# A new order of TensorE's work in the expert loop of a two-layer hybrid encoder

## The chip, the cores and the metric

The kernel runs on one core of a Trainium2 chip. The metric is the time of one execution on the device in microseconds (us), the median over several runs. A core has five engines with instruction streams of their own (TensorE, VectorE, ScalarE, GpSimd, SyncE, in the profile PE, DVE, ACT, POOL, SP) and 16 DMA engines that move data between HBM and SBUF. The profile lists TensorE's weight loads apart from its matmuls, as PEld. Engines wait for each other by semaphores.

## What is computed

A trunk of two layers on 512 tokens of 1024 features, all in float32. Each layer has a mixer (three kinds of attention and a convolution) and a mixture of experts. Only the experts are touched here:

```
lg = xt @ w_rg;  grp = argmax(lg)                 # 4 groups
le = xt @ w_re[grp];  top_v, top_i = top_k(le, 2) # 2 of 8 experts in the group
gates = p_grp * softmax(top_v)
eid = grp * 8 + top_i                             # 32 experts in all
...
def run(args):                                    # the tokens xe of one expert
    hdn = silu(xe @ w_gate[e_i]) * (xe @ w_up[e_i])
    return hdn @ w_down[e_i]
```

An expert has three matrices, gate and up (1024 x 512) and down (512 x 1024), 2.1 MB each. 512 tokens with two experts each make 1024 rows for 32 experts, 32 rows for one on the average.

## The kernel before

Each layer first computes the mixer and the router, and then goes through all 32 experts in a fixed order. Each engine has its part of that loop, written out by hand; the parts meet at semaphores that count how often a PSUM bank was filled (`filled[b]`, by TensorE) and emptied (`drained[b]`, by VectorE or ScalarE).

An expert e goes through these steps:

- GpSimd gathers the expert's token rows from HBM into one of two buffers `xg` (`gather`, L1005, an indirect DMA). It waits until TensorE has turned the tokens that lay in that buffer.
- TensorE turns them (`turn_tokens`, L1387, 8 transposes, banks 3 and 4). ScalarE (L1686) and VectorE (L733, `expert_tokens`) copy them, scaled, into the single buffer `xgT`.
- TensorE multiplies by gate and up (`gate_up`, 8 pairs of matmuls of logic, banks 0 and 1). A narrow expert has up to 64 tokens, and the two products of a pair run side by side in two halves of the array (L1409); a wide one has up to 128, and they follow one another (L1407). In the profile each product is two instructions.
- ScalarE takes the silu of gate (L1694), VectorE multiplies it with up (`expert_hidden`, L744) into the single buffer `hid`: the product rows.
- TensorE turns the product rows (`turn_hidden`, L1440, bank 2). ScalarE copies them to SBUF (L1700).
- TensorE multiplies by down (`down`, banks 5 and 6). VectorE scales the result into one of two buffers (`expert_rows`, L752 and L754), and GpSimd scatters it to HBM (`scatter`, L1015).

TensorE's loop is unrolled over `TURN` = 10 experts. Its order for an expert k is: turn of k's product rows, down of k, gate and up of k+1, tokens of k+2. After the loop come turn of 30, gate and up of 31, down of 30, turn of 31, down of 31.

SyncE loads the weights. There are 10 buffers of one matrix each (`NBUF`); matrix m goes to the buffer of matrix m - 10, each in two halves. The order is gate, up, down of every expert (at the end: gate and up of 30, gate and up of 31, down of 30, down of 31). The first 10 are loaded while the mixer and the router still compute; of the others the first half waits until the first half of the old matrix has been used, and the second half until all of it has:

```
old = m - NBUF
c, e = old % 3, old // 3
sp.wait_ge(down_half if c == 2 else gate_up_half, TURN * it + (NE * l + e + 1))
load_half(m, TURN * it + m // 3, 0)
sp.wait_ge(filled[b], TURN * it + (expert_bank(l, b) + e + 1))
load_half(m, TURN * it + m // 3, 1)
```

SyncE works these off in order, so a load that has to wait holds up those behind it. Matrix 12 of the count from 0 (the 13th, gate of expert 4) takes the place of down of expert 0, and so on: gate of e waits for down of e - 4, up of e for gate of e - 3, down of e for up of e - 3.

After the experts of a layer, the scattered rows are read back and added to the residual stream; the next layer, or the final norm, follows.

Of the kernel before, what the change touches and what calls it, by code (L numbers as in the profile page):

```python
# [32 lines left out]
NE = NG * EPG  # L33
# [84 lines left out]
def ada_at(l, step):  # L118

    return ADA_STEPS.index(step) if step in ADA_STEPS else None  # L120
# [22 lines left out]
TURN = NBUF  # L143
# [156 lines left out]
def program(nc, a):  # L300
    bank_of = plan_banks()
    ctx = ExitStack()
    with ctx:  # L303
# [237 lines left out]
        def wide_words(eng, l):  # L541

            eng.wait_ge(over_ready, l + 1)
            return [eng.value_load(wide[l][0:1, j:j + 1], min_val=0, max_val=2 ** HE - 1) for j in range(2)]

        def by_width(eng, words, it, j, body):

            with eng.If(((words[j] >> it) & 1) > 0):
                body(P)
            with eng.Else():  # L550
                body(HALF)
# [18 lines left out]
        def expert_bank(l, b):  # L570
            return bank_of[(l, "exp", b)][1]
# [150 lines left out]
        def experts_dve(dve, l):  # L722
            def at(b, e):
                return e + expert_bank(l, b)

            def expert_tokens(e, j):

                dve.wait_ge(filled[4], at(4, e) + 1)
                if not isinstance(e, int) or e >= 1:
                    dve.wait_ge(filled[1], at(1, e))  # L730
                for q in range(4):
                    k = 4 + q
                    last = dve.tensor_scalar(xgT[:, k, :], ps[:, 4, P * q:P * q + P], modc[:, 3, k:k + 1],  # L733
                                             modc[:, 2, k:k + 1], ALU.mult, ALU.add)
                last.then_inc(drained[4], 1)

            def expert_hidden(e, it, j):

                def body(w):
                    dve.wait_ge(filled[1], at(1, e) + 1)  # L740
                    dve.wait_ge(drained[0], at(0, e) + 1)
                    if not isinstance(e, int) or e >= 1:
                        dve.wait_ge(filled[2], at(2, e))
                    dve.tensor_tensor(hid[0:w, :], ps[P - w:P, 1, :], sil[0:w, :], ALU.mult).then_inc(drained[1], 1)  # L744
                by_width(dve, words, it, j, body)

            def expert_rows(e, it, j):
                def body(w):
                    dve.wait_ge(filled[5], at(5, e) + 1)
                    if not isinstance(it, int) or it >= 1 or l:  # L750
                        dve.wait_ge(yrow_out[j], 16 * it + 16 * l * HE)  # L751
                    dve.tensor_tensor(yexp[j][0:w, 0:512], ps[0:w, 5, :], gate[0:w, 1, 0:512], ALU.mult).then_inc(drained[5], 1)  # L752
                    dve.wait_ge(filled[6], at(6, e) + 1)
                    dve.tensor_tensor(yexp[j][0:w, 512:D], ps[P - w:P, 6, :], gate[0:w, 1, 512:D], ALU.mult).then_inc(drained[6], 1)  # L754
                by_width(dve, words, it, j, body)

            words = wide_words(dve, l)
            expert_tokens(0, 0)
            expert_hidden(0, 0, 0)
            expert_tokens(1, 1)  # L760
            expert_rows(0, 0, 0)
            expert_hidden(1, 0, 1)
            expert_tokens(2, 0)
            expert_rows(1, 0, 1)
            expert_hidden(2, 1, 0)
            expert_tokens(3, 1)
            with dve.Fori(1, HE - 1) as it:
                expert_rows(2 * it, it, 0)
                expert_hidden(2 * it + 1, it, 1)
                expert_tokens(2 * it + 2, 0)  # L770
                expert_rows(2 * it + 1, it, 1)
                expert_hidden(2 * it + 2, it + 1, 0)
                expert_tokens(2 * it + 3, 1)
            expert_hidden(NE - 1, HE - 1, 1)
            expert_rows(NE - 2, HE - 1, 0)
            expert_rows(NE - 1, HE - 1, 1)
            with on_overflow(dve, l):
                with dve.Fori(0, NE * (NBLK - 1)) as n:
                    dve.wait_ge(over_pe[l], 4 * n + 1)
                    for q in range(4):  # L780
                        k = 4 + q
                        last = dve.tensor_scalar(xgT[:, k, :], ps[:, 4, P * q:P * q + P], modc[:, 3, k:k + 1],
                                                 modc[:, 2, k:k + 1], ALU.mult, ALU.add)
                    last.then_inc(over_dve[l], 1)
                    dve.wait_ge(over_act[l], 3 * n + 2)
                    dve.tensor_tensor(hid, ps[:, 1, :], sil, ALU.mult).then_inc(over_dve[l], 1)
                    dve.wait_ge(over_pe[l], 4 * n + 4)
                    dve.tensor_tensor(yexp[0], ps[:, 5:7, :].rearrange("p b n -> p (b n)"), gate[:, 1, :], ALU.mult).then_inc(over_dve[l], 1)
# [143 lines left out]
        def _(pool):  # L932
# [11 lines left out]
            for l in range(DEPTH):  # L944
# [20 lines left out]
                for hp in range(2):  # L965
                    await_drained(pool, (l, "score", LAST_U["DA"[hp]], 1))
                    for h in range(2):
                        for up in range(2):
                            n = rows_b * GRID_W
# [4 lines left out]
                    for h in range(2):  # L974
                        n = rows_b * GRID_W
# [22 lines left out]
                def gather(e):  # L998

                    def body(w):  # L1000
                        if e == 0:
                            pool.wait_ge(gidx_ready, l + 1)
                        if e >= 2:
                            pool.wait_ge(filled[4], expert_bank(l, 4) + e - 1)
                        pool.indirect_dma_start(xg[e % 2][0:w, :], None, xn2_d[l],  # L1005
                                                bass.IndirectOffsetOnAxis(ap=gidx[0:w, e:e + 1], axis=0),
                                                bounds_check=last_token, oob_is_err=False).then_inc(xg_in[e % 2], 16)
                    by_width(pool, words, e // 2, e % 2, body)
# [8 lines left out]
                            .then_inc(yrow_out[e % 2], 16)  # L1017
                    by_width(pool, words, e // 2, e % 2, body)

                for e in range(2):  # L1020
                    gather(e)
                for e in range(NE):
                    if e + 2 < NE:
                        gather(e + 2)
                    scatter(e)
                pool.wait_ge(more_ready, l + 1)
                with on_overflow(pool, l):
# [17 lines left out]
        def _(pe):  # L1045
# [73 lines left out]
            for l in range(DEPTH):  # L1119
# [148 lines left out]
                for i in range(NSTEP):  # L1268
# [4 lines left out]
                    if ada_at(l, i - MOD_LAG) is not None:  # L1273
                        n = ada_at(l, i - MOD_LAG)
# [59 lines left out]
                n = TT * NE + NE  # L1334
# [44 lines left out]
                def turn_tokens(q, n):  # L1379
                    e, j = expert(q, n), n % 2  # L1380
                    pe.wait_ge(xg_in[j], 8 * TURN * q + 16 * (l * HE + n // 2 + 1))
                    for half in range(2):
                        b = 3 + half
                        await_bank_free(b, e)
                        for q in range(4):
                            k = 4 * half + q
                            last = pe.transpose(bank_e(b).rearrange("p (a s) -> p a s", a=4)[:, q, :], xg[j][:, k:D:KD], ident)  # L1387
                        last.then_inc(filled[b], 1)
# [46 lines left out]
                def turn_hidden(q, n):  # L1435
                    e, j = expert(q, n), n % 2
                    pe.wait_ge(drained[1], at(1, e) + 1)
                    await_bank_free(2, e)
                    for c in range(KE):
                        last = pe.transpose(ps[:, 2, P * c:P * c + P], hid[:, c:DE:KE], ident)  # L1440
                    last.then_inc(filled[2], 1)

                def down(q, n):
                    e, j = expert(q, n), n % 2
                    weights = weights_of(n, 2)

                    def body(w):
                        pe.wait_ge(drained[2], at(2, e) + 1)
                        for half in range(2):
                            await_bank_free(5 + half, e)  # L1450
                        ends = pair(w, [bank_e(5), bank_e(6)], lambda k: hidT[:, k, :],
                                    lambda c, k: weights[2 * k + c], KE, lambda h: half_arrived(q, n, 2, h), down_half)
                        for c in range(2):
                            ends[c].then_inc(filled[5 + c], 1)
                    by_width(pe, words, TURN // 2 * q + n // 2, j, body)
# [4 lines left out]
                    idle_products(2, 1)  # L1460
                gate_up(0, 0)
                turn_tokens(0, 1)
                with pe.Fori(0, NE // TURN) as q:
                    for n in range(TURN):
                        turn_hidden(q, n)
                        down(q, n)
                        gate_up(q, n + 1)
                        turn_tokens(q, n + 2)
                turn_hidden(NE // TURN, 0)
                gate_up(NE // TURN, 1)  # L1470
                down(NE // TURN, 0)
                turn_hidden(NE // TURN, 1)
# [666 lines left out]
```

## Time and profile before

| | |
|---|---|
| runs | 1800.71 us median of 3 (1795.8 to 1801.16) |
| profiled execution | 1799.69 us, its span 1797.9 us |
| PE busy | 1584.6 us, 88% of the span |
| PEld busy | 763.9 us, 42% |
| DVE busy | 694.6 us, 39% |
| ACT busy | 435.6 us, 24% |
| POOL busy | 195.2 us, 11% |
| HBM read, written | 520.99 MB, 23.86 MB |
| TensorE's mean granted clock | 0.970 of 2.4 GHz |

The span goes from the first to the last instruction of the program; the execution's own time has some microseconds around it. Busy times are unions of an engine's instructions; a share of the span mixes stages with different limits. The first expert stage lies at about 406 to 896 us of the span, the second at about 1281 to 1770.

### The profile page before, as it was taken

What the parts mean: (1) busy time and instruction counts of PE and PEld (TensorE: products, weight loads), DVE (VectorE), ACT (ScalarE), POOL (GpSimd) and SP (SyncE); (2) the same over time, 40 slices, a digit from 0 to 9 for tenths busy, and PEclk for the clock granted to TensorE, in tenths of its full rate; (3) what the DMA queues carried; (4) which work ended last, traced back from release to release, by engine and by line L of the source; (5) the groups of instructions that cost most, each with busy time, mean ns of one, the idle gap of its engine ahead of it and who ended that gap; (6) DMA issues with size and microseconds to landing.
All of it is one profiled execution on the core that took longest, in us unless ns stands there. A gap on an engine that the chain in (4) does not pass through costs nothing. (4 is left out here: it accounts for less than half of the span.)

```text
span 1797.9 us, 22391 instructions
## 1 busy us (share of the span) xinstructions
PE 1584.6 (88%) x7494; PEld 763.9 (42%) x7494; DVE 694.6 (39%) x1436; ACT 435.6 (24%) x989; POOL 195.2 (11%) x200
## 2 busy tenths in 40 slices
PE   5999998998998998877889999999899979878883
PEld 2455655453333343333345555455433334323331
DVE  1677576352222112222256855743522222212124
ACT  2111467112111112111121016741211111211112
POOL 0000022111111011110000002111110101101010
PEclk8999999989999999999999999999999989999997
DMA  9625533179999999999982365213899999999994
GB/s 361 233 71 196 202 115 112 50 297 400 406 398 405 408 403 398 410 408 415 374 303 94 107 220 198 79 48 108 308 404 399 399 411 403 405 414 405 395 408 187
DMA packets 124295, 528.50 MB, mean 294 GB/s; under 512 B 17184, under 2 KB 23328, under 8 KB 77568
## 3 DMA queue, kind: packets, MB, share of 16 engines
q1 hardware_dynamic: 106704, 491.50, 69.7%
q0 software_dynamic: 12480, 24.51, 4.3%
q10 hardware_dynamic: 4976, 10.55, 1.6%
q8 instruction: 102, 1.67, 0.4%
q14 instruction: 33, 0.27, 0.0%
HBM read 520.99 MB, written 23.86 MB: 303 GB/s over the span
## 5 line engine op out<-in xcount | busy, mean ns | idle before, releaser
L1409 PE MATMUL ps<-ring,arena 128*64 128x512 f32 x1696 | 479.2, 608 | 57.0 <-ACT arena L1700 27.9
L1409 PEld LDWEIGHTS ps<-ring,arena 128*64 128x64 f32 x1696 | 154.3, 140 | 287.8 <-issue 275.9
L1050 PE MATMUL ps<-ring,hT 128*128 128x512 f32 (+1 forms) x768 | 254.4, 486 | 2.2 <-DMA ring<-in_w_in 1.3
L1694 ACT ACTIVATE arena<-ps 128x512 f32<-128x512 f32 x64 | 38.2, 597 | 765.6 <-PE ps L1409 714.6
L744 DVE TENSOR_TENSOR arena<-ps,arena 64x512 f32<-64x512 f32 (+1 forms) x64 | 44.4, 693 | 463.0 <-ACT arena L1694 384.3
L1050 PEld LDWEIGHTS ps<-ring,hT 128*128 128x128 f32 x768 | 144.2, 190 | 101.8 <-issue 90.7
L752 DVE TENSOR_TENSOR arena<-ps,gate 64x512 f32<-64x512 f32 (+1 forms) x64 | 43.7, 683 | 289.9 <-PE ps L1409 269.7
L1015 POOL DMA_INDIRECT yexp_d<-arena,masks x64 | 59.5, 930 | 847.3 <-DVE arena L754 768.4
L1409 PE MATMUL ps<-home,arena 128*64 128x512 f32 x320 | 124.7, 609 | 15.8 <-ACT arena L1700 5.1
L1409 PE MATMUL ps<-hT,arena 128*64 128x512 f32 x304 | 113.5, 595 | 9.2 <-ACT arena L1700 5.4
L1263 PE MATMUL ps<-ring,hT 128*128 128x512 f32 x256 | 112.5, 595 | 0.0
L1409 PE MATMUL ps<-work,arena 128*64 128x512 f32 x288 | 106.5, 595 | 6.6 <-ACT arena L1700 5.1
L1686 ACT ACTIVATE arena<-ps,modc 128x128 f32<-128x128 f32 x256 | 96.5, 457 | 37.0 <-PE ps L1387 31.4
L1409 PE MATMUL ps<-arena 128*64 128x512 f32 x200 | 81.9, 620 | 11.2 <-ACT arena L1700 5.5
L1832 DVE SCALAR_TENSOR_TENSOR work<-z,small,work 128x512 f32<-128x512 f32 x120 | 90.0, 751 | 3.9
L733 DVE TENSOR_SCALAR arena<-ps,modc 128x128 f32<-128x128 f32 x256 | 87.5, 404 | 5.5 <-PE ps L1387 1.8
L1387 PEld LDWEIGHTS ps<-cst,arena 128*128 128x128 f32 x512 | 62.2, 194 | 51.7 <-issue 51.7
L1440 PE MATMUL ps<-cst,arena 128*128 128x128 f32 x256 | 48.6, 313 | 31.6 <-DVE arena L744 20.1
L1387 PE MATMUL ps<-cst,arena 128*128 128x128 f32 x512 | 73.7, 287 | 2.4 <-DVEq L1798 2.4
L1205 PE MATMUL ps<-arena 64*128 64x512 f32 (+1 forms) x256 | 72.7, 647 | 0.0
L1263 PEld LDWEIGHTS ps<-ring,hT 128*128 128x128 f32 x256 | 47.8, 190 | 57.1 <-issue 57.1
L1005 POOL DMA_INDIRECT arena<-xn_d,masks x64 | 63.0, 984 | 39.3 <-issue 18.4
(224 smaller groups left out, 1744.6 us busy)
## 6 DMA issues: line engine op xcount, KB each, us to landing
ring<-in_w_exp_down SPq DMA_DIRECT2D x78, 1024.0 KB
ring<-in_w_exp_gate SPq DMA_DIRECT2D x76, 1024.0 KB
ring<-in_w_exp_up SPq DMA_DIRECT2D x76, 1024.0 KB
ring<-in_w_ada SPq DMA_DIRECT2D x24, 2048.0 KB, 10.8
ring<-in_w_in SPq DMA_DIRECT2D x8, 2048.0 KB, 22.1
home<-in_w_exp_gate SPq DMA_DIRECT2D x16, 1024.0 KB
hT<-in_w_exp_up SPq DMA_DIRECT2D x14, 1024.0 KB, 23.3
work<-in_w_exp_gate SPq DMA_DIRECT2D x12, 1024.0 KB, 25.7
```

The costliest lines, as they stand in the source:

```text
L733: last = dve.tensor_scalar(xgT[:, k, :], ps[:, 4, P * q:P * q + P], modc[:, 3, k:k + 1], modc[:, 2, k:k + 1], ALU.mult, ALU.add)
L744: dve.tensor_tensor(hid[0:w, :], ps[P - w:P, 1, :], sil[0:w, :], ALU.mult).then_inc(drained[1], 1)
L1005: pool.indirect_dma_start(xg[e % 2][0:w, :], None, xn2_d[l], bass.IndirectOffsetOnAxis(ap=gidx[0:w, e:e + 1], axis=0), bounds_check=last_t ...
L1015: pool.indirect_dma_start(yexp_d[l], bass.IndirectOffsetOnAxis(ap=lst[0:w, e:e + 1], axis=0), yexp[e % 2][0:w, :], None, bounds_check=last ...
L1050: last = pe.matmul(out, lhs(k), rhs(k), start=(k == 0), stop=(k == n - 1))
L1205: fills(pe.matmul(bank(key), qkT[g][p0:p0 + n, hp, P * t:P * t + P], qkT[g][p0:p0 + n, 2 + hp, :], start=True, stop=True, tile_position=(p ...
L1263: last = pe.matmul(bank(key), yT[:, k, P * t:P * t + P], slot(unit)[:, k, :], start=(k == K_OUT[0]), stop=(k == K_OUT[-1]))
L1387: last = pe.transpose(bank_e(b).rearrange("p (a s) -> p a s", a=4)[:, q, :], xg[j][:, k:D:KD], ident)
L1409: last = [pe.matmul(outs[c][HALF * c:HALF * c + HALF, :], lhs(k)[:, 0:HALF], rhs(c, k), start=(k == 0), stop=(k == n - 1), tile_position=( ...
L1440: last = pe.transpose(ps[:, 2, P * c:P * c + P], hid[:, c:DE:KE], ident)
L1686: last = act.activation(xgT[:, q, :], ps[:, 3, P * q:P * q + P], ACT.Identity, scale=modc[:, 3, q:q + 1], bias=modc[:, 2, q:q + 1])
L1832: ins = dve.scalar_tensor_tensor(conv[f], z[:, f, k:k + S], w, conv[f], ALU.mult, ALU.add)
```

## The change

Three engines get another order; no instruction of work is added or removed.

- TensorE: gate and up of k+1, tokens of k+2, down of k, turn of k+1's product rows. The turn of 0 moves ahead of the loop, and the one behind the loop is now its last step.
- VectorE: the rows of k are scaled after the product and the tokens that follow them in TensorE's new order.
- GpSimd: three gathers ahead of the loop in place of two, and in the loop the gather for k+3, not for k+2, ahead of the scatter of k. There are still two buffers `xg`.

ScalarE's and SyncE's programs stay as they are.

```
@@ expert_tokens/expert_rows/expert_hidden on VectorE
             expert_tokens(1, 1)
-            expert_rows(0, 0, 0)
             expert_hidden(1, 0, 1)
             expert_tokens(2, 0)
-            expert_rows(1, 0, 1)
+            expert_rows(0, 0, 0)
             expert_hidden(2, 1, 0)
             expert_tokens(3, 1)
+            expert_rows(1, 0, 1)
             with dve.Fori(1, HE - 1) as it:
-                expert_rows(2 * it, it, 0)
                 expert_hidden(2 * it + 1, it, 1)
                 expert_tokens(2 * it + 2, 0)
-                expert_rows(2 * it + 1, it, 1)
+                expert_rows(2 * it, it, 0)
                 expert_hidden(2 * it + 2, it + 1, 0)
                 expert_tokens(2 * it + 3, 1)
+                expert_rows(2 * it + 1, it, 1)
@@ GpSimd
-                for e in range(2):
+                for e in range(3):
                     gather(e)
                 for e in range(NE):
-                    if e + 2 < NE:
-                        gather(e + 2)
+                    if e + 3 < NE:
+                        gather(e + 3)
                     scatter(e)
@@ TensorE
                 gate_up(0, 0)
                 turn_tokens(0, 1)
+                turn_hidden(0, 0)
                 with pe.Fori(0, NE // TURN) as q:
                     for n in range(TURN):
-                        turn_hidden(q, n)
-                        down(q, n)
                         gate_up(q, n + 1)
                         turn_tokens(q, n + 2)
-                turn_hidden(NE // TURN, 0)
+                        down(q, n)
+                        turn_hidden(q, n + 1)
                 gate_up(NE // TURN, 1)
                 down(NE // TURN, 0)
                 turn_hidden(NE // TURN, 1)
```

## Rows read from the trace of the kernel before

**Rows 1.** The page: DMA share in 40 slices; GpSimd's gathers, median us to landing.

```profile
DMA  9625533179999999999982365213899999999994
...
arena<-xn_d,masks POOLq DMA_INDIRECT x64, 7.4
```

**Rows 2.** Windows in the expert stages: engines' busy us, PE clock, DMA share, GB/s.

```profile
410.00:500.00 90.00, 81.89 (x388) 32.67 (x386) 20.62 (x42) 16.21 (x36) 11.22 (x12) 0.98 1.02 404
...
800.00:880.00 80.00, 63.34 (x304) 26.97 (x302) 18.08 (x39) 14.28 (x33) 8.45 (x9) 1.00 1.01 413
...
1300.00:1400.00 100.00, 92.15 (x400) 38.54 (x397) 22.34 (x46) 17.73 (x40) 13.36 (x14) 1.00 1.02 403
...
1700.00:1750.00 50.00, 40.30 (x186) 15.78 (x184) 10.31 (x21) 8.11 (x18) 4.68 (x5) 0.97 1.01 412
```

**Rows 3.** TensorE's waits, 405 to 900 us: total us, times, longest us.

```profile
PE ps L1409 <- ACT arena L1700: 25.0, 28, 1.1
...
PE ps L1440 <- DVE arena L744: 10.1, 27, 0.7
```

**Rows 4.** Timeline of TensorE, end of layer 0's experts: start us, duration us, what.

```profile
870.32 0.61 PE L1409 MATMUL ps<-home,arena 128*64 128x512 f32 x1 [1.89 <-DMA arena<-in_w_exp_up]
...
877.34 1.16 PE L1387 MATMUL ps<-cst,arena 128*128 128x128 f32 x8
...
880.42 0.61 PE L1409 MATMUL ps<-ring,arena 128*64 128x512 f32 x1 [0.89 <-DMA hT<-in_w_exp_up]
...
887.31 3.63 PE L1409 MATMUL ps<-ring,arena 128*64 128x512 f32 x16
890.88 0.75 PE L1440 MATMUL ps<-cst,arena 128*128 128x128 f32 x4
```

**Rows 5.** Timeline of TensorE, end of layer 1's experts.

```profile
1693.36 8.78 PE L1409 MATMUL ps<-ring,arena 128*64 128x512 f32 x32 [3.31 <-DMA ring<-in_w_exp_up]
...
1726.24 0.61 PE L1409 MATMUL ps<-ring,arena 128*64 128x512 f32 x1 [2.73 <-DMA hT<-in_w_exp_up]
...
1742.48 1.09 PE L1409 MATMUL ps<-home,arena 128*64 128x512 f32 x1 [2.44 <-DMA ring<-in_w_exp_up]
...
1751.04 1.16 PE L1387 MATMUL ps<-cst,arena 128*128 128x128 f32 x8
...
1753.95 10.52 PE L1409 MATMUL ps<-ring,arena 128*64 128x512 f32 x48 [0.70 <-DVE arena L733]
```

**Rows 6.** Timeline of SyncE's loads, start of layer 1's experts.

```profile
1288.97 3.73 SPq L862 DMA_DIRECT2D home<-in_w_exp_up  x2
1292.74 0.91 SPq L862 DMA_DIRECT2D ring<-in_w_exp_down  x2
1297.58 2.07 SPq L862 DMA_DIRECT2D ring<-in_w_exp_gate  x2
```

**Rows 7.** Timeline of TensorE, then of VectorE, start of layer 1's experts.

```profile
1295.61 10.52 PE L1409 MATMUL ps<-ring,arena 128*64 128x512 f32 x48 [0.96 <-ACT arena L1700]
...
1293.80 1.37 DVE L733 TENSOR_SCALAR arena<-ps,modc 128x128 f32<-128x128 f32 x4
```

**Rows 8.** Windows at the start of layer 1's experts, columns as in rows 2.

```profile
1288.00:1290.00 2.00, 2.00 (x12) 0.75 (x10) 0.00 (x0) 0.00 (x0) 0.00 (x0) 1.00 0.22 51
1290.00:1292.00 2.00, 2.00 (x12) 0.69 (x8) 0.00 (x0) 0.00 (x0) 0.00 (x0) 1.00 0.87 274
1290.00:1302.00 12.00, 10.60 (x54) 4.50 (x52) 3.44 (x7) 2.70 (x6) 0.31 (x1) 1.00 0.95 365
```

**Rows 9.** Start of layer 0's experts: load to `work`, a window, VectorE.

```profile
L862 SPq DMA_DIRECT2D work<-in_w_exp_gate x2: 327/380/433, 404.0 to 404.4; - x2
...
DMA to landing us min/median/max: 17.4/17.4/17.4
...
422.00:432.00 10.00, 9.89 (x46) 3.47 (x48) 1.38 (x2) 0.00 (x0) 1.88 (x2) 1.00 1.02 413
...
420.30 1.37 DVE L733 TENSOR_SCALAR arena<-ps,modc 128x128 f32<-128x128 f32 x4
```

More of the change, by code:

```diff
@@ L760, in experts_dve @@
             expert_tokens(1, 1)
-            expert_rows(0, 0, 0)
             expert_hidden(1, 0, 1)
             expert_tokens(2, 0)
-            expert_rows(1, 0, 1)
+            expert_rows(0, 0, 0)
             expert_hidden(2, 1, 0)
             expert_tokens(3, 1)
+            expert_rows(1, 0, 1)
             with dve.Fori(1, HE - 1) as it:
-                expert_rows(2 * it, it, 0)
                 expert_hidden(2 * it + 1, it, 1)
                 expert_tokens(2 * it + 2, 0)
-                expert_rows(2 * it + 1, it, 1)
+                expert_rows(2 * it, it, 0)
                 expert_hidden(2 * it + 2, it + 1, 0)
                 expert_tokens(2 * it + 3, 1)
+                expert_rows(2 * it + 1, it, 1)
             expert_hidden(NE - 1, HE - 1, 1)
@@ L1018, in scatter @@
                     by_width(pool, words, e // 2, e % 2, body)
-                for e in range(2):
+                for e in range(3):
                     gather(e)
                 for e in range(NE):
-                    if e + 2 < NE:
-                        gather(e + 2)
+                    if e + 3 < NE:
+                        gather(e + 3)
                     scatter(e)
@@ L1462, in _ @@
                 turn_tokens(0, 1)
+                turn_hidden(0, 0)
                 with pe.Fori(0, NE // TURN) as q:
                     for n in range(TURN):
-                        turn_hidden(q, n)
-                        down(q, n)
                         gate_up(q, n + 1)
                         turn_tokens(q, n + 2)
-                turn_hidden(NE // TURN, 0)
+                        down(q, n)
+                        turn_hidden(q, n + 1)
                 gate_up(NE // TURN, 1)
```

## The prediction, made before the change was run

> **What bounds the kernel now.** I read the page's slices first, then the windows over the expert stages, then TensorE's waits there, and last the two ends of each stage line by line.
>
> The page's DMA slices [rows 1] show a long block of nines in each half of the span: these are the two expert stages (one a layer). The windows say it sharply [rows 2]: in 410:500, 800:880, 1300:1400 and 1700:1750 the mean busy share of the 16 DMA engines is 1.01 or 1.02, at 403 to 413 GB/s. An expert has three matrices of 2.1 MB, 6.3 MB, so some 15.6 us at 404 GB/s. The transfers alone take 32 x 15.6 = 500 us of a layer, and from the first window to the last they never have a gap (10 of a layer's 96 matrices are loaded ahead of its stage). TensorE is busy 82 of 90 us at the start of layer 0 but only 63 of 80 near its end [rows 2]. The reader is to see a stage in which TensorE looks nearly full and yet doesn't set the pace: the weights do. What TensorE still decides is when the stream can start (a buffer must have been used before it is filled again) and what is left to compute when the last weights are there.
>
> TensorE's waits in layer 0 [rows 3] are what the change aims at: 25.0 us in 28 waits for ScalarE's copy of the turned product rows (L1700), 10.1 us in 27 for VectorE's product (L744). For both layers that is about 70 us. Removed time on an engine that then waits for weights is worth nothing in the middle of the stage.
>
> **What is taken away.** Both waits are covered afterwards. L1700, for which TensorE now waits 0.96 us [rows 7], gets gate and up of k+1 and tokens of k+2 as its cover, 8.2 us. L744 was late by 10.1 / 27 = 0.4 us behind the tokens alone [rows 3], and down comes in between as well, 3.6 us. TensorE's own cost of a narrow expert becomes gate and up 7.02 (870.32 to 877.34), tokens 1.16, down 3.57 (887.31 to 890.88), turn 0.75 [rows 4], together 12.50 us, where the stream gives one expert in about 15.6. So TensorE waits some 3.1 us per expert at the gate of the next one. Credit in the middle: 0, and the cover that makes it 0 is the stream of rows 2.
>
> **First cost: the end of each stage.** The last loads come in the order gate, up of 30, gate, up of 31, down of 30, down of 31. In layer 1 TensorE waits for up of 30 until 1742.48 [rows 5], with down of 29 already done; in layer 0 until 870.32 [rows 4]. From there TensorE's own work sets the end: it waits for no weights in layer 1, and 0.89 us in layer 0. After the change down of 29 stands behind gate and up of 30 and tokens of 31, so it falls into this end. Before, from the start of the tokens of 31 to gate of 31: 877.34 to 880.42 = 3.08 us [rows 4] and 1751.04 to 1753.95 = 2.91 [rows 5]. After: 1.16 + 3.57 + 0.75 = 5.48 us. Cost 2.4 us in layer 0 and 2.6 in layer 1, both on the path through down of 31, its scatter and the rows read back. Bounds 2.0 and 3.0 each.
>
> **Second cost: the start of the stream.** SyncE issues the loads in the fixed order gate, up, down. The first 10 matrices lie in buffers already. The 11th takes gate 0's buffer, the 12th up 0's, the 13th down 0's, and it and the two behind it in SyncE's queue wait for the first half of down 0. Those two need only gate and up 1, which will be done; they queue in vain. In layer 1 today: 11th and 12th are issued at 1288.97 to 1292.74, the 13th at 1297.58 [rows 6], 1.97 us after down 0 starts at 1295.61 [rows 7]. After the change gate 1 starts when its tokens are in SBUF, 1293.80 + 1.37 + 0.1 = 1295.3 (DVE L733) [rows 7]; then 7.02 and 1.16 and 1.97: the 13th goes out at 1305.45, 7.9 us later than now. What does the queue hold meanwhile? Issued at 1288.97, data flow from about 1290.6 (share 0.22 in 1288:1290, 274 GB/s in 1290:1292), and 1290:1302 moves 12 x 365 = 4.38 MB [rows 8]. The two matrices are 4.19 MB, so the queue is empty at 1301.5. The next data come at 1305.45 + 1.6 = 1307.05. Idle: 5.5 us, which no later point gives back, as the stream is full from 1300 to 1750. Bounds 3.5 (queue drains later, data start sooner) and 8 (TensorE a tokens' wait later).
>
> In layer 0 the queue is full when the stage begins: the 10th matrix lands 17.4 us after its issue at 404.37, at 421.8 [rows 9]. The two after it, 4.19 MB at the 413 GB/s of 422:432, last until 432.0. Gate 1 starts at 420.30 + 1.37 + 0.1 = 421.8, and the 13th goes out at 421.8 + 7.02 + 1.16 + 1.97 = 431.95, its data at 433.55. Idle: 1.5 us, bounds 0 and 3.5.
>
> Does it happen again one expert later? In layer 1 the three matrices freed by down 0 carry the stream from 1307.05 to 1322.6. Down 1 starts at 1303.5 + 3.57 + 0.75 + 7.02 + 1.16 = 1316.0, and the load that waits for it goes out at 1318.0, with data at 1319.6. The margin of 3.0 us grows by 3.1 with each narrow expert. No.
>
> **Third cost: TensorE's clock.** After a wait of 3.31 us gate and up took 8.78 instead of 7.0 (1693.36), and after 2.44 us the next matmul took 1.09 us where it else takes 0.61, and the pass until the tokens 8.56 (1742.48 to 1751.04); after 2.73 us the matmul at 1726.24 took its 0.61 [rows 5]. So a fall costs 1.5 to 1.8 us and is about as likely as not; it is hidden except at gate of 30. Layer 1 pays it already. In layer 0 the wait there was 1.89 us with a matmul of 0.61 behind it [rows 4], and becomes 15.6 - 12.5 = 3.1: near to the 3.31, so I take 1.7 us, bounds 0 and 3.4 (both layers).
> The Trainium skill (TensorE: Matmul & The Clock Gate, HAM oscillation) warns of just this order of things: each wait for a transfer between short batches of matmuls sends the engine back to 1.2 GHz, so that every batch starts slow. By that rule both ends pay, by rows 5 one does at least; it would add the 1.7 us that stand above, and rows 5 agree for two waits of three.
>
> **GpSimd and the rest.** A third gather ahead of the loop waits for the tokens of 0 and goes out as gather 2 does today. In the loop gather k+3 waits for tokens of k+1, which TensorE now does before down of k-1, so it goes out right behind scatter k-1, two gate-and-up passes ahead of its use, some 20 us, where a gather lands after 7.4 [rows 1]. Without this part of the change gather k+2 would have one pass of 7 us, and TensorE would wait for it. VectorE's and ScalarE's work is the same in number and order of data. Cost 0.
>
> **Sum.** 2.4 + 1.5 + 1.7 in layer 0, 2.6 + 5.5 in layer 1: 13.7 us. The profiled execution took 1799.7 us in all (span 1797.9), which gives 1813.4. The median of the runs is 1.0 us above it: 1814.4, say 1814. With the bounds (4.0 + 3.5 + 0 and 6.0 + 11.5 + 3.4) 7.5 to 21: 1808 to 1822.
>
> **Rivals.**
> Only the end costs. If the queue of layer 1 held more than 4.19 MB, or SyncE's loads were limited by something else, the start would be hidden and 5.0 us remain: 1806. For it speaks that in layer 0 almost all is covered; against it that 1288:1290 has a share of 0.22, so the queue was empty [rows 8].
> TensorE is the bound after all. Then the 70 us of rows 3 go, 1730. It decides wherever the DMA share falls under 1 between two loads; the windows show no such place [rows 2]. In favour stands that TensorE waits for no weights in the first half of a stage. The Trainium skill (Perfetto Trace Analysis, Optimization Strategies) says to keep the matmul engine as full as possible by removing what it waits for; by that rule this is the outcome, and rows 2 disagree.
> The stream's rate moves. The same loads run at 403 to 413 GB/s in different stretches [rows 2]. Gathers that fall elsewhere between them could make the stream 1.5% denser, 14 us of 940: 1800 with the costs above, 1794 with these at their lowest. Nothing in the profile says which way.
> The stream starves more than once. Every hold costs up to one down's wait. The margin of 3.0 us at down 1 falls if TensorE is late by more (a wait for tokens, a slow instruction fetch): 5 to 10 us for each of two or three holds, 1835. Against it: TensorE gains 3.1 us an expert.
>
> **How the numbers follow.** Forecast 0.65, only the end 0.13, TensorE the bound 0.04, the rate 0.09, more starving 0.09. The predicted time is 1814. From 1801 to 1826 leaves out TensorE as bound, most of the rate and the starving, 0.20. 0.3% is 5.4 us, about what a measurement of this kernel can tell from no change. Slower: the forecast but for 0.03 of it, half of "only the end" and the starving, 0.78. Faster: TensorE bound and two thirds of the rate, 0.10. Same: the rest, 0.12.
>
> **What would show it.** The waits for L1700 and L744 are gone from TensorE's list, and the waits for weights grow by about as much. The DMA share stays at 1.02 in the middle. In layer 1 SyncE issues the 13th matrix near 1305 in place of 1297.6, and a window of 2 us around 1304 shows a share near 0. Down of 29 stands between tokens of 31 and turn of 30, and gate of 31 starts 5.5 us after the tokens of 31. Wrong it would be if the share is under 1 in more places, if the stage is shorter between the first load and the last landing, or if gathers land late and TensorE waits at L1387.

## The result, and the profile after

The changed kernel took 1811.89 us (median of 4 runs, 1806.88 to 1813.27) beside 1800.84 for the kernel before (4 runs, 1795.8 to 1801.16). The ratio is 1.0068 with a 95% interval of 1.0055 to 1.0082, so +12.2 us [9.9, 14.8]. This ratio is taken over the single runs and isn't the quotient of the medians, which lie 11.05 us apart. 1814 was forecast, with 1801 to 1826 as the range. The profiled execution of the changed kernel took 1806.88 us (span 1805.1), the lowest of its four. Profile against profile the difference is therefore only 7.2 us, and rows of the trace account for these 7.2 and not for the 12.

The page's DMA slices of the changed kernel are those of [rows 1] but for one digit:

```profile
DMA  9625533179999999999982365213799999999994
```

The slice in which layer 1's experts begin (1264 to 1309) has 7 in place of 8. The rest of what changed is finer than a slice. The waits of TensorE in 405 to 905 (total us, times, longest us):

```profile
PE ps L1409 <- DMA ring<-in_w_exp_up: 20.8, 9, 4.0
PE ps L1409 <- DMA arena<-in_w_exp_up: 11.9, 3, 4.4
PE ps L1409 <- issue: 9.3, 3, 3.3
...
PE ps L1440 <- DVE arena L744: 0.4, 1, 0.4
```

The kernel before had the largest of these rows too, over 405 to 905:

```profile
PE ps L1409 <- DMA ring<-in_w_exp_up: 11.1, 6, 2.6
```

The reader is to see two things. The 35.1 us of [rows 3] in waits for L1700 and L744 are down to 0.4, as intended. In their place stand waits for weights, 20.8 + 11.9, and 3.5 + 3.5 + 0.9 + 0.6 in four smaller rows, 41.2 us in 16 waits, up to 4.4 us each. Before, they were 11.1 and 7.3 in smaller rows, 18.4 us in 11 waits. (The 9.3 us of "issue" are put down to no releaser; before, such rows had 5.7.) TensorE now waits for the stream, no longer for ScalarE. The growth of 22.8 us is less than the 34.7 that went: a part of the rest went into slower matmuls, as the windows below show.

Windows of the changed kernel: the middle of both expert stages, then their first 100 us, then the two places where the 13th load is late.

```profile
450.00:860.00 410.00, 362.67 (x1566) 145.04 (x1564) 89.36 (x182) 70.12 (x156) 49.32 (x53) 0.94 1.02 407
1320.00:1740.00 420.00, 362.11 (x1596) 142.81 (x1594) 90.76 (x184) 70.72 (x157) 50.65 (x54) 0.93 1.02 404
...
415.00:515.00 100.00, 94.56 (x456) 37.43 (x454) 26.12 (x54) 21.57 (x48) 13.98 (x15) 0.99 0.99 384
1287.70:1387.70 100.00, 98.61 (x434) 40.87 (x430) 22.69 (x47) 18.88 (x42) 12.38 (x13) 1.00 0.94 365
...
428.00:436.00 8.00, 8.00 (x42) 3.36 (x40) 3.44 (x7) 2.70 (x6) 0.34 (x1) 1.00 0.71 251
1304.00:1310.00 6.00, 6.00 (x32) 2.78 (x32) 2.90 (x7) 2.29 (x6) 0.00 (x0) 1.00 0.33 94
1306.00:1308.00 2.00, 2.00 (x12) 0.64 (x10) 1.20 (x4) 0.61 (x2) 0.00 (x0) 1.00 0.03 8
```

And the kernel before in the windows that answer to the first four and to 428:436 (its stage of layer 1 starts 1.7 us earlier):

```profile
450.00:860.00 410.00, 357.32 (x1602) 147.18 (x1602) 90.75 (x184) 69.90 (x156) 50.99 (x54) 0.99 1.02 406
1320.00:1740.00 420.00, 358.47 (x1648) 149.01 (x1647) 94.85 (x194) 75.22 (x168) 50.81 (x54) 0.97 1.02 405
...
415.00:515.00 100.00, 90.73 (x442) 36.55 (x439) 24.06 (x49) 19.27 (x43) 13.09 (x14) 1.00 1.02 406
1286.00:1386.00 100.00, 92.08 (x398) 38.59 (x394) 21.28 (x43) 17.25 (x39) 11.48 (x12) 1.00 0.99 391
...
428.00:436.00 8.00, 6.47 (x34) 2.87 (x30) 2.06 (x5) 2.70 (x6) 1.88 (x2) 1.00 1.03 399
```

In the middle the stream is the same, share 1.02 at 404 to 407 GB/s, whatever TensorE does. TensorE's granted clock fell from 0.99 to 0.94 in the first of these two windows and from 0.97 to 0.93 in the second, and its busy time rose by 5.35 and 3.64 us with fewer instructions recorded: it fills a part of its new slack by being slower, and this costs nothing there. At the start the stream is not the same: over 100 us 22 GB/s are missing in layer 0 and 26 in layer 1, 2.2 and 2.6 MB. TensorE is busier there than before (98.61 of 100 us in layer 1), and yet this is where the stage loses time.

SyncE in layer 1, answering to [rows 6]:

```profile
1290.71 3.73 SPq L862 DMA_DIRECT2D home<-in_w_exp_up  x2
1294.48 0.91 SPq L862 DMA_DIRECT2D ring<-in_w_exp_down  x2
1307.42 2.07 SPq L862 DMA_DIRECT2D ring<-in_w_exp_gate  x2
```

The 13th matrix goes out at 1307.42. Gate 0 of this stage starts at 1287.02 here and at 1285.29 before, so in the frame of before that is 1305.7; forecast was 1305.45. In layer 0 it goes out at 431.75, forecast 431.95.

TensorE at the end of layer 0, answering to [rows 4], then at the end of layer 1, answering to [rows 5], from gate of 29 on:

```profile
871.46 1.08 PE L1409 MATMUL ps<-home,arena 128*64 128x512 f32 x1 [3.14 <-DMA arena<-in_w_exp_up]
...
879.80 1.16 PE L1387 MATMUL ps<-cst,arena 128*128 128x128 f32 x8
880.89 3.65 PE L1409 MATMUL ps<-work,arena 128*64 128x512 f32 x16
884.48 0.75 PE L1440 MATMUL ps<-cst,arena 128*128 128x128 f32 x4
885.15 0.64 PE L1409 MATMUL ps<-ring,arena 128*64 128x512 f32 x1
...
1732.41 1.09 PE L1409 MATMUL ps<-ring,arena 128*64 128x512 f32 x1 [4.10 <-DMA hT<-in_w_exp_up]
...
1742.06 1.16 PE L1387 MATMUL ps<-cst,arena 128*128 128x128 f32 x8
...
1748.60 0.61 PE L1409 MATMUL ps<-home,arena 128*64 128x512 f32 x1 [1.12 <-DMA ring<-in_w_exp_up]
...
1755.69 1.16 PE L1387 MATMUL ps<-cst,arena 128*128 128x128 f32 x8
1756.78 3.65 PE L1409 MATMUL ps<-work,arena 128*64 128x512 f32 x16
...
1761.05 10.52 PE L1409 MATMUL ps<-ring,arena 128*64 128x512 f32 x48
```

Down of 29 (x16, 3.65 us) now stands between the tokens of 31 and gate of 31, and the distance between these is 5.35 and 5.36 us. The pass of gate and up of 30 takes 879.80 - 871.46 = 8.34 us in layer 0 after a wait of 3.14, and 1755.69 - 1748.60 = 7.09 in layer 1 after 1.12. In layer 1 the slow pass is one earlier: gate of 29 waited 4.10 us, and its pass took 1742.06 - 1732.41 = 9.65.

With this the profile-to-profile difference closes. From the start of gate 0 to the end of down 31 the stages took 487.1 and 484.5 us before, 491.7 and 489.9 after, +10.0. In layer 0: gate 30 starts 1.1 us later (871.46 against 870.32), its pass is 1.3 longer, tokens to gate 31 2.3 longer, 4.7. In layer 1: gate 30 is 6.1 - 1.7 = 4.4 later, its pass 1.5 shorter (7.09 against 8.56), tokens to gate 31 2.45 longer, 5.4. The attention part between the stages came out 3.1 us shorter in this execution (gate 0 of layer 1 starts only 1.7 us later, though the end of layer 0 moved by 4.8); nothing of it was changed, and I take this as the scatter of single executions. From the end of down 31 to gate 0 of layer 1 it is 389.0 us before and 386.0 after, and it lies between 386.1 and 390.4 in the traces of nine of the versions below (all but the one whose gathers come late and the two that load half the bytes). The +10.0 of the two stages lies inside the [9.9, 14.8] of all runs.

### The profile page after: what moved, and what is told of

Read it like the earlier page. It is cut to its first block and busy times, and to the rows that moved or that the text cites. A ratio compares the mean times of both kernels' runs of the same rounds, so it can differ in the third digit from the quotient of the medians.

```text
span 1805.1 us, 22403 instructions
## 1 busy us (share of the span) xinstructions
PE 1613.4 (89%) x7494; PEld 764.2 (42%) x7494; DVE 694.7 (38%) x1436; ACT 435.7 (24%) x989; POOL 194.5 (11%) x200
## 5 line engine op out<-in xcount | busy, mean ns | idle before, releaser
L1409 PE MATMUL ps<-ring,arena 128*64 128x512 f32 x1696 | 506.9, 628 | 72.0 <-issue 26.7
L744 DVE TENSOR_TENSOR arena<-ps,arena 64x512 f32<-64x512 f32 (+1 forms) x64 | 44.4, 693 | 622.7 <-ACT arena L1694 538.2
L1694 ACT ACTIVATE arena<-ps 128x512 f32<-128x512 f32 x64 | 38.2, 597 | 587.7 <-PE ps L1409 549.9
L1409 PE MATMUL ps<-home,arena 128*64 128x512 f32 x320 | 130.5, 629 | 20.9 <-DMA arena<-in_w_exp_up 11.9
L1409 PE MATMUL ps<-hT,arena 128*64 128x512 f32 x304 | 130.7, 655 | 14.2 <-DMA ring<-in_w_exp_up 9.8
L1409 PE MATMUL ps<-work,arena 128*64 128x512 f32 x288 | 110.3, 609 | 0.6 <-DMA home<-in_w_exp_up 0.6
L1409 PE MATMUL ps<-arena 128*64 128x512 f32 x200 | 89.5, 661 | 7.9 <-DMA ring<-in_w_exp_up 6.9
L1700 ACT ACTIVATE arena<-ps 128x512 f32<-128x512 f32 x64 | 38.2, 597 | 208.7 <-PE ps L1440 208.5
L1387 PE MATMUL ps<-cst,arena 128*128 128x128 f32 x512 | 74.2, 288 | 2.1 <-DVEq L1798 2.1
```

Of the source, the lines that this page charges most:

```text
L1409: last = [pe.matmul(outs[c][HALF * c:HALF * c + HALF, :], lhs(k)[:, 0:HALF], rhs(c, k), start=(k == 0), stop=(k == n - 1), tile_position=( ...
```

## The experiments

Each ratio is against the kernel before, run beside it on the same chip; its own time there was 1798.58 to 1800.15 us (medians of 11 to 22 runs). Ratios come from the single runs again, and a cost in us is worked out from the ratio. 0.001 is 1.8 us. "After" is the changed kernel.

**The start alone, taken away.** After with SyncE's refills of each pass ordered up, down, gate of an expert, so that the 13th and 14th loads go into the buffers of gate and up 1, and the one that waits for down 0 comes behind them:

```
-                for m in range(NBUF, 3 * TURN):
+                def freed(first):
+                    return [m for e in range(TURN) for m in (3 * e + 1, 3 * e + 2, 3 * e) if m >= first]
+                for m in freed(NBUF):
...
-                    for m in range(3 * TURN):
+                    for m in freed(0):
```

> The changed kernel, with SyncE's refills in the order up, down of an expert and then its gate, which is the order in which TensorE now frees their buffers. If the hold of the 13th matrix costs what I took it for (DMA idle of 1.5 to 2.8 us in layer 0 and 4.4 to 5.5 in layer 1), the time falls by 6 to 8 us against the changed kernel, to a ratio of about 1.002 to 1.003, and the window around 1304 to 1310 us is full again. If the start is covered and only the end costs (rival), nothing moves: 1.006 to 1.007. If TensorE's waits for weights grow, since gate of an expert now lands last, it shows as later gate-and-up passes in the middle, but not in the end, as the last six loads keep their order.

1.0033 [1.0020, 1.0046], 1804.48 us. The dips are gone:

```profile
428.00:436.00 8.00, 8.00 (x42) 3.45 (x38) 2.52 (x6) 2.10 (x5) 0.00 (x0) 1.00 1.03 415
1304.00:1310.00 6.00, 6.00 (x32) 2.55 (x30) 2.06 (x5) 2.11 (x5) 0.00 (x0) 1.00 1.01 414
```

The start theory stands. This version has a side effect, though: in every pass the gate lands last of the three. The next one avoids it:

```
-                for m in range(NBUF, 3 * TURN):
+                for m in [m for e in range(TURN) for m in (3 * e + 1, 3 * e + 2, 3 * e) if m >= NBUF]:
```

> The changed kernel with SyncE's refills in the order up, down, gate in the first pass alone (experts 3 to 9). It takes the start cost away and leaves the end as the change made it. With the loads of the first pass in this order in all passes the ratio was 1.0033; if gate landing last cost something at the end there, this is lower, 1.002 to 1.003; if not, the two are the same.

1.0014 [1.0004, 1.0023], 1800.59 us. With the order changed in the first pass alone, 0.54% of the 0.68% are gone, 9.7 us by the difference of the ratios (with both intervals, about 7 to 13). Gate-last in the later passes costs some 3.4 us (1.0033 against 1.0014; the two ran on different chips, each against its own runs of the kernel before, and their intervals nearly touch).

**The start alone, put into the kernel before.** SyncE holds the 13th matrix until TensorE has done up of 1, with TensorE's order untouched (`filled[1]` counts ups that are done):

```
+                    if m == NBUF + 2:
+                        sp.wait_ge(filled[1], expert_bank(l, 1) + 2)
```

> The kernel before, TensorE's order untouched, with one wait added on SyncE: the 13th matrix of each layer isn't issued until gate and up of expert 1 are done. It makes the start cost alone. In layer 1 it goes out at about 1306.1 in place of 1297.6, in layer 0 at about 432.6. Expected DMA idle 6.2 and 2.2 us: 5 to 8 us more than before, ratio 1.003 to 1.0045. If the stream can make up for a late refill, the ratio is 1.000 to 1.001.

1.0049 [1.0037, 1.0062], 1806.62 us: 8.8 us [6.7, 11.2], above what I expected. The same dip appears in a kernel that has neither of the other parts (SyncE's load, then the window):

```profile
1307.30 0.80 SPq L862 DMA_DIRECT2D ring<-in_w_exp_gate  x2
...
1302.00:1310.00 8.00, 7.07 (x38) 3.07 (x34) 2.02 (x5) 2.63 (x6) 1.90 (x2) 1.00 0.47 138
...
415.00:515.00 100.00, 90.63 (x444) 36.69 (x440) 24.06 (x49) 19.47 (x43) 13.08 (x14) 1.00 0.99 392
1286.00:1386.00 100.00, 91.92 (x394) 38.31 (x395) 20.92 (x43) 16.28 (x37) 11.48 (x12) 1.00 0.94 370
```

Over the first 100 us of the stages 14 and 21 GB/s are missing here, 1.4 and 2.1 MB, or 3.4 and 5.4 us at the rates of before. In its trace gate of 30 starts 1.4 and 4.7 us later than before, counted from gate 0 of the same layer.

**The end alone, put into the kernel before.** In the pass of experts 20 to 29 (and in the two before it) the last down goes behind the tokens, VectorE's rows of 29 behind the tokens of 31 (its rows of 9 and 19 stay where they were, for which TensorE waits up to 2.9 us in the middle of the stage):

```
-                        down(q, n)
+                        if n < TURN - 1:
+                            down(q, n)
                         gate_up(q, n + 1)
                         turn_tokens(q, n + 2)
+                        if n == TURN - 1:
+                            down(q, n)
```

> The kernel before, but down of every tenth expert (9, 19, 29) stands behind gate and up and the tokens that follow, and VectorE's rows of 29 behind the tokens of 31. It makes the end cost alone: from tokens of 31 to gate of 31 some 5.5 us in place of 2.9 to 3.1, so 2.4 us in layer 0 and 2.6 in layer 1, ratio 1.002 to 1.0035. If the end costs nothing, 1.000.

1.0029 [1.0018, 1.0040], 1804.89 us: 5.2 us [3.2, 7.2]. Its end of layer 0:

```profile
868.54 1.09 PE L1415 MATMUL ps<-home,arena 128*64 128x512 f32 x1 [6.52 <-DMA arena<-in_w_exp_up]
...
877.02 1.16 PE L1393 MATMUL ps<-cst,arena 128*128 128x128 f32 x8
878.11 3.65 PE L1415 MATMUL ps<-work,arena 128*64 128x512 f32 x16
```

The order is that of after. TensorE now waits 6.52 us for weights with down of 29 still to do, and its clock is lower when it starts (1.09 us a matmul), so 5.2 us is the end with its clock cost together (in layer 1 the wait is 7.01 us, the first matmul takes 1.08); the prediction had 5.0 and 1.7 for these.

**The end alone, taken away.** After with down of 29 put back ahead of gate and up of 30:

```
+                        if n == TURN - 1:
+                            down(q, n)
                         gate_up(q, n + 1)
                         turn_tokens(q, n + 2)
-                        down(q, n)
+                        if n < TURN - 1:
+                            down(q, n)
```

> The changed kernel, but at every tenth expert (9, 19, 29) down of k stands ahead of gate and up of k+1, as it did before. It takes down of 29 out of the end behind the last waits for weights. Expected: 2.4 us less in layer 0 and 2.6 in layer 1, so 5 us less than the changed kernel, ratio about 1.004; from tokens of 31 to gate of 31 it is 2.9 to 3.1 us again instead of 5.5. Experts 9 and 19 lie in the middle, where the stream hides it. If the loss came from the start alone, the ratio stays at 1.007.

1.0052 [1.0039, 1.0064], 1808.46 us. That is 3 us of the 5 expected, and its interval overlaps that of after, so it isn't shown that it gave back anything. TensorE's end of layer 0 shows why it is not more:

```profile
865.15 3.65 PE L1409 MATMUL ps<-ring,arena 128*64 128x512 f32 x16
...
870.58 3.65 PE L1409 MATMUL ps<-work,arena 128*64 128x512 f32 x16 [1.09 <-DVE arena L754]
...
881.03 1.16 PE L1387 MATMUL ps<-cst,arena 128*128 128x128 f32 x8
```

Down of 28 and down of 29 now stand next to each other, the second waits 1.09 us for VectorE to empty the accumulators of the first (L754), and gate of 30 starts at 870.58 + 3.65 = 874.2 without a wait for weights. Counted from gate 0 of the layer (410.62 here, 409.34 in after) that is 1.5 us later than in after, 463.6 against 462.1. The work was moved from behind the last landing to a place where it fills the slack and overflows it. So I spread it over three experts:

```
+                        if n >= TURN - 3:
+                            down(q, n)
                         gate_up(q, n + 1)
                         turn_tokens(q, n + 2)
-                        down(q, n)
+                        if n < TURN - 3:
+                            down(q, n)
```

> The changed kernel, but down of k stands ahead of gate and up of k+1 for the last three experts of every ten (27, 28, 29 at the end), so that the down that is made up for falls where TensorE still has some 3 us of slack an expert. With down 29 alone moved, the trace showed two downs between gate and up of 29 and of 30, which made it late itself. If that is why the earlier mend gave back only 3 us, this one gives back all of the end, 4 to 5.5 us: ratio 1.0035 to 1.0045. If the end costs for another reason (clock, rows or scatters late), it stays at 1.005.

1.0050 [1.0034, 1.0066], 1808.59 us, no better. The pair of downs is earlier, but now the downs behind it wait for L754. TensorE in layer 0, then VectorE:

```profile
857.05 10.52 PE L1409 MATMUL ps<-ring,arena 128*64 128x512 f32 x48 [2.14 <-DVE arena L754]
...
871.95 5.35 PE L1409 MATMUL ps<-work,arena 128*64 128x512 f32 x16 [2.14 <-DVE arena L754]
```

```profile
856.12 0.69 DVE L754 TENSOR_TENSOR arena<-ps,gate 64x512 f32<-64x512 f32 x1
```

This is the second half of VectorE's rows of 27. Down of 27 had ended at 842.24 + 3.65 = 845.9, and VectorE had stood idle for 11.41 us until 853.41, but its program still has the changed order, with the rows behind the product and the tokens that follow; so down of 28 waited for them. Both of these experiments put back TensorE's part of the end and not VectorE's. A version with both was not run.

**Both taken away.** First the load order of all passes with down of 29 put back:

> Both edits at once: refills in the order in which buffers are freed, and down of 29 ahead of gate and up of 30. If the two costs are all there is and add up, the whole 11 us comes back: ratio 0.999 to 1.001, with the waits for ScalarE and VectorE gone from TensorE all the same. That would show that 70 us of removed waits are worth nothing here. If TensorE's pace counts anywhere (rival), it is faster than before by more than 0.3%. If something third costs (clock, gathers), it stays at 1.002 or more.

1.0062 [1.0047, 1.0078], 1808.87 us, far from the 1.000 expected. My theory of two independent repairs fell here. With the gate landing last, TensorE no longer waits for weights behind gate of 29 (in layer 1 that one waits 2.44 us), its own chain sets the end, and two downs lie in that chain. In layer 1 gate of 30 starts at about 1753, and at about 1746.5 in the version with the load order alone. Then the first-pass order with the spread downs:

> As down_from_27, and SyncE's refills go out in the order up, down, gate in the first pass alone (experts 3 to 9), and in the old order after it, so that gate of the last experts doesn't land last. If the start (6 to 7 us) and the end (5 us) are the whole loss, nothing is left of it: ratio 0.999 to 1.001, while TensorE no longer waits for L1700 and L744 in 7 of 10 experts. If it stays at 1.003 or more, a third cost exists that I haven't named.

1.0011 [0.9999, 1.0022], 1801.62 us. This is no more than the first-pass order alone has (1.0014), so this repair of the end added nothing measurable; but it shows that nothing large is left over once start and end are accounted for.

**Is the stream really the bound?** Both kernels with refills of half the bytes; the other half of each buffer keeps what lay there, so the numbers computed aren't the reference's:

```
+                    if m >= NBUF or not isinstance(e, int) or e != m // 3:
+                        dst = pieces[0][0][1] if b == PIECES else places[b][:, n * h:n * h + n]
...
+                        sp.dma_start(dst[:, 0:n // 2], flat[c][e][:, n * h:n * h + n // 2]).then_inc(half_in[h][b], 16)
+                        return
```

> The kernel before with every refill of a buffer cut to half its bytes (the other half of each matrix is what lay there before, so the numbers computed aren't the reference's). It takes the stream's limit away. TensorE then sets the pace: its waits for weights go, 18 us in layer 0 and 17 in layer 1, so about 1765 us, ratio 0.98. If the stream was no limit, no change.

> The changed kernel with every refill cut to half its bytes in the same way. With TensorE setting the pace the removed waits for L1700 and L744 (about 70 us in all) show at last: about 1695 us, ratio 0.94 to 0.945, some 70 us under the kernel before with halved refills. If those waits were not worth their time even on a TensorE that sets the pace, the two are equal.

0.9653 [0.9630, 0.9676], 1737.22 us, and 0.9289 [0.9267, 0.9310], 1671.57 us. First the kernel before, its waits and its middle (lines are 10 higher here, L1710 is L1700), then after in its middle:

```profile
PE ps L1419 <- ACT arena L1710: 24.8, 28, 1.1
PE ps L1450 <- DVE arena L744: 12.5, 29, 1.3
...
450.00:860.00 410.00, 374.28 (x1710) 153.55 (x1708) 96.22 (x196) 75.20 (x168) 51.71 (x55) 1.00 0.71 232
```

```profile
450.00:830.00 380.00, 370.66 (x1680) 146.48 (x1678) 96.25 (x196) 75.65 (x168) 51.69 (x55) 0.98 0.75 254
```

With the share at 0.71 the same order of TensorE is worth 1737.22 - 1671.57 = 65.6 us. With the share at 1.02 it is worth less than nothing. The waits are the same in both (25.0 and 10.1 in [rows 3], 24.8 and 12.5 here); what differs is who sets the pace. This is the plainest of the experiments.

**GpSimd's part.** After with the gathers issued as before (two ahead of the loop, then k+2), and the kernel before with the gathers issued as after:

```
-                for e in range(3):
+                for e in range(2):
...
-                    if e + 3 < NE:
-                        gather(e + 3)
+                    if e + 2 < NE:
+                        gather(e + 2)
```

> The changed kernel with GpSimd's order of before: the gather for k+2 ahead of the scatter of k. The tokens of k+2 then have one pass of gate and up (7 us) between the issue of their gather and their use, where a gather takes 7.4 us or more: TensorE waits at L1387 by 1 to 4 us an expert, 30 to 100 us in all. In the middle it eats the slack of 3.1 us; beyond that it costs. Expected ratio 1.007 to 1.02. If it is 1.007 with no waits at L1387, this part of the change was not needed.

1.1201 [1.1186, 1.1216], 2014.61 us, missed by far. TensorE's waits in 405 to 1000, a window, and one of the passes:

```profile
PE ps L1387 <- DMA arena<-xn_d,masks: 111.1, 25, 6.8
...
600.00:700.00 100.00, 83.56 (x290) 34.94 (x287) 15.93 (x33) 11.46 (x26) 9.59 (x10) 0.89 0.91 337
...
655.87 1.97 PE L1387 MATMUL ps<-cst,arena 128*128 128x128 f32 x8 [5.30 <-DMA arena<-xn_d,masks]
```

Gather k+2 stands in GpSimd's queue behind the scatter of k-1, which waits for the rows that TensorE now computes a pass later. What is left for the gather is shorter than its landing (median 8.4 us in this kernel), and TensorE waits 4.4 us in the mean, 25 times in layer 0. That exceeds the 3.1 us by which TensorE was ahead; TensorE falls behind, the loads behind it are issued later (share 0.91), and behind such waits its clock is lower (0.89 in the window, tokens in 1.97 us instead of 1.16). I had put only the excess over the slack into the sum.

> The kernel before with GpSimd's part of the change alone: three gathers ahead, and gather k+3 ahead of scatter k. In TensorE's old order the tokens of k+1 are turned ahead of down of k, so the gather waits for nothing late. Ratio 0.999 to 1.001. If it is slower by more, the gathers themselves took part in the loss.

0.9979 [0.9969, 0.9988], 1795.61 us: 3.8 us faster than the kernel before and the fastest of all versions that load every byte. GpSimd in this kernel, then in the kernel before:

```profile
619.58 0.92 POOL L1015 DMA_INDIRECT yexp_d<-arena,masks  x1 [6.73 <-DVE arena L754]
625.49 0.95 POOL L1005 DMA_INDIRECT arena<-xn_d,masks  x1 [5.00 <-PE ps L1387]
```

```profile
619.96 0.92 POOL L1015 DMA_INDIRECT yexp_d<-arena,masks  x1 [12.21 <-DVE arena L754]
621.19 0.96 POOL L1005 DMA_INDIRECT arena<-xn_d,masks  x1 [0.30 <-issue]
```

The gather goes out 5.9 us after a scatter, where before it is 1.2 us behind. In after it is again 1.3 us behind (617.90 and 619.22), since TensorE's order moved the tokens ahead of the rows. Whether the spacing is the cause I can't say: the rate in 450:860 is 407 in this kernel and 406 GB/s before, 0.25%, which over 450 us would be 1.1 us a layer, at the edge of what such a window resolves; the two stages took 485.8 and 481.7 us in its profile, 1.3 and 2.8 less than before. Of the 2.8, TensorE's clock has 1.5. In layer 1 gate of 30 starts here without a wait for weights, right behind down of 29:

```profile
1739.86 0.61 PE L1409 MATMUL ps<-home,arena 128*64 128x512 f32 x1
...
1746.88 1.16 PE L1387 MATMUL ps<-cst,arena 128*128 128x128 f32 x8
```

The pass takes 7.02 us and not the 8.56 of [rows 5]. Why its weights are there earlier stays open.

## Why the prediction came out as it did

**What bounds the kernel: right.** Credit for the 70 us was 0. The middle kept its share and rate, and half the bytes turned the same change into 65.6 us. The rivals "TensorE is bound" and, with 404 to 407 GB/s beside 405 and 406, "the rate moves" (by 1.5%) are out. The waits for weights grew by 22.8 us in layer 0 and not by the 35 or so that went: the 3.1 us of waiting per expert were taken up in part by the lower clock. The Trainium skill (Perfetto Trace Analysis, Optimization Strategies) gives the aim of keeping the matmul engine as busy as possible, and names for it the engines that block the critical path. With the share at 0.71 ScalarE's and VectorE's copies were on that path and taking them away was worth 65.6 us; with the share at 1.02 they were not, and TensorE's busy time rose from 1584.6 to 1613.4 us while the kernel became slower.

**The start: right in mechanism, its size open within 2 or 3 us.** The 13th matrix was forecast within 0.3 us in both layers, the idle window was there (0.03 in 1306:1308). The sum had 1.5 + 5.5 = 7.0 us. Put in alone the start costs 8.8 [6.7, 11.2], taken away it gives 9.7 (7 to 13); both lie above 7.0, and 7.0 lies at the lower end of both intervals. What the traces show per layer goes both ways. The bytes missing in the first 100 us are 2.2 MB in layer 0, 5.4 us at 406 GB/s, and 2.6 MB in layer 1, 6.6 us at 391, more than forecast. The share of DMA time shows 3 and 5 us less (1.02 to 0.99, 0.99 to 0.94). Gate of 30 is later by 1.1 and 4.4 us in after, 1.4 and 4.7 with the start put in alone, less than forecast. So it isn't shown that a missing byte is lost to the end. What the prediction had too simple is the queue as a tank that is full until it is empty: the share is 0.71 over 8 us of layer 0 where 1.5 us of idle were worked out, and in layer 1 it comes back below its level (0.73 in 1308:1310).

**The end: right.** 5.48 us from tokens of 31 to gate of 31 was forecast, 5.35 and 5.36 measured. The two differences, 2.3 and 2.45, stand against 2.4 and 2.6.

**The clock: wrong in its sum.** 1.7 us was added for layer 0, where 1.3 came (8.34 against 7.02 after a wait of 3.14). But layer 1, said to pay "already", stopped paying at gate of 30: the clock had fallen at gate of 29, whose pass of 9.65 us used up most of the wait that would have come next, so only 1.12 us were left, and the pass of 30 took 7.09 in place of 8.56. The net is -0.2 us. The step looked at the layer in which a wait grows and not at the one in which it shrinks. The Trainium skill (TensorE: Matmul & The Clock Gate, HAM oscillation) tells of a kernel in which every batch behind a wait for a transfer starts at the lower clock. This execution agrees for gate of 30 in layer 0 (after 3.14 us) and gate of 29 in layer 1 (after 4.10), and gate of 30 in layer 1 started at the full clock after 1.12, so one end paid and not both.

**Gathers at nothing: right for the whole, wrong for the part.** In after no gather is waited for. Alone the part gains 3.8 us where nothing was forecast, and without it the change costs 2014.61 - 1811.89 = 203 us; the prediction said that TensorE "would wait for it" and gave no number.

**The sum.** Parts measured alone are 8.8 + 5.2 = 14.0 us, and 10.2 with the 3.8 that GpSimd's part gains in the kernel before; the whole is 12.2 [9.9, 14.8], the forecast was 13.7. By the middle values of the runs the start was forecast some 2 us too low; the clock was 1.9 too high in the profiled execution, and the gathers' gain was left out. These partly cancelled: the total is nearer than its terms, which is luck. "Only the end costs" (1806) is excluded by the start's experiments, and starving more than once shows nowhere in the middle (share 1.02).

## What to carry to other kernels

Ask first who sets the pace in the stage, and test it by halving the other's load: the same waits were worth 65.6 us and nothing. A later instruction on the engine that frees buffers also moves every load queued behind the one it frees; order the queue by when buffers come free, in the first pass alone (9.7 of the 12.2 us). Move no work behind the last landing of a stage; to move it back, put back every engine that takes part; and price a wait that is repeated against the slack per round: waits of 4.4 us against a slack of 3.1 became 203 us.

## What was not expected of the hardware

- The clock fell after a wait of 3.14 us (first matmul 1.08 us), and before the change after 2.44 but not after 2.73 [rows 5]; the length of the wait alone does not tell it. A fall at one expert (gate of 29, after 4.10) took away the wait and the fall at the next.
- Around the dip of layer 0, worked out as 1.5 us (0.6 MB), 2.2 MB are missing within 100 us, and yet gate of 30 came only 1.1 us later in that execution. Missing bytes at the start of a stage are not yet time lost at its end.
- Gathers issued 5.9 us behind a scatter and not 1.2 went with a kernel 0.21% [0.12, 0.31] faster; 1.5 us of it is TensorE's clock at the end of layer 1, the cause of the rest is open.
